# Gated recurrence: the low parts of weight units and head outputs formed on VectorE instead of GpSimd

## The chip, the core and the metric

The program runs on one core of a Trainium2 chip. The metric is the device time of one execution in microseconds (us). TensorE does the matrix products, VectorE and ScalarE the elementwise work, GpSimd a share of it, and SyncE issues the loads. In the profile these engines are called PE (its weight loads PEld), DVE, ACT, POOL and SP. L1494 is line 1494 of the kernel file.

## What is computed

A trunk of four layers, each a token mixer and a gated feed-forward block, on 528 positions of 1024 channels in float32. The change lies in the mixer of the second layer, a gated linear recurrence with 8 heads:

```python
def hgrn2_mixer(a, w_in, lb, g_o, w_o):
    q, f, i_in, g = jnp.split(a @ w_in, 4, axis=-1)
    q = jax.nn.silu(q)
    forget = lb + (1.0 - lb) * jax.nn.sigmoid(f)
    log_f = jnp.log(forget)
    k = 1.0 - forget
    o = gla_chunkwise(q, k, i_in, log_f, HGRN_CHUNK)   # per head, chunks of 16
    o = rms_norm(o, g_o) * jax.nn.silu(g)
    return o @ w_o
```

Every large product is made of float32 values that are cut in two: a high part x_hi (x rounded to the matrix type) and a low part x_lo = x - x_hi. Three products, hi·hi, hi·lo and lo·hi, are added up.

## The kernel before

**Weights come as a stream of units.** A unit is 128 x 1024 float32: eight 128 x 128 blocks, the weights of one tile of 128 output channels. SyncE loads unit u into slot u mod 4 of `raw`, ScalarE writes its high part into `wr` (`round_unit`, L208, counted by `hi_ready`), and GpSimd writes its low part (`split_unit`, L216, counted by `lo_ready`). TensorE waits on `lo_ready` before it multiplies with the unit (`project`, L238). The load of unit u+4 into the same slot waits for the low part of unit u. Rounding and splitting run 3 units ahead of TensorE (`AHEAD`).

**The mixer is a hand-written pipeline over heads.** A prologue projects head 0. A loop of 7 iterations then does the attention of head i (steps without a dash) mixed with the projections of head i+1 (steps with a dash), and an epilogue does the attention of head 7. Each engine walks the same list of steps in this order and does its own part of each:

```python
X_SEQ = ["VK", "M", "f'", "OM", ("S", 0), "e1'", "e2'", "q'", ("S", 1), ("O", 0), ("S", 2), ("O", 1), ("S", 3),
         "ri'", ("O", 2), ("O", 3), "sq", "rg'", "e3'", "e4'", "Q", "i'", "g'", "N", "F", "e5'"]
```

f', q', i', g' are the four projections of the next head; VectorE copies each out of PSUM (L1505). S and O are the scores and outputs of the four blocks of 128 positions: VectorE masks the scores (L1590), updates the state (L1594), reduces (L1600), and copies each output out of PSUM (L1606). e3' and e4' form the decayed queries and keys of the next head (L1494, the last levels of it with ScalarE, L1624). Q is the reciprocal root of the mean square of the head's output, twelve small dependent steps on VectorE (L277 to L293). N spreads it over the partitions by a small product (PE L260). F multiplies the output with its gate into `fac`, from which ScalarE writes the high part of the head's output into `hid` and GpSimd the low part (L1689); `hid` is read by the output projection behind the epilogue. e5' forms the next head's gate (L1494). VK transposes values and keys on TensorE (L1429, L1432), and waits until VectorE has copied out g'.

**PSUM has four tiles in a ring.** The product of tile g waits until tile g-4 was copied out (`tile_free`, an ordered count). So i' waits for VectorE's copy of O1. TensorE runs i' in two pieces, with O2 and O3 between them.

ScalarE rounds a unit at the steps f', q', ri' and rg'; GpSimd followed with its low part at the same steps, as soon as the high part stood.

Of the kernel before, what the change touches and what calls it, by code (L numbers as in the profile page):

```python
# [20 lines left out]
F32 = mybir.dt.float32  # L21
F32R = mybir.dt.float32r
ALU = mybir.AluOpType
# [14 lines left out]
AHEAD = 3  # L38
# [8 lines left out]
HEADS = 8  # L47
# [60 lines left out]
def trunk(nc, a, stages):  # L108
# [7 lines left out]
    with ctx:  # L116
        def sem(name):
            return ctx.enter_context(nc.semaphore(name))
# [19 lines left out]
        hid = sb("hid", [P, KT, 2, T], F32R)  # L138
# [24 lines left out]
        lo_ready = sem("lo_ready")  # L163
# [46 lines left out]
        def split_unit(pool, u0, i=0, per=0):  # L210

            if u0 >= n_units and not per:
                return
            s = u0 % RING
            pool.wait_ge(hi_ready, u0 + i * per + 1)
            pool.tensor_tensor(wr[:, s, 1].rearrange("p a b -> p (a b)"), raw[:, s, :],  # L216
                               wr[:, s, 0].rearrange("p a b -> p (a b)").bitcast(F32), ALU.subtract).then_inc(lo_ready, 1)
# [226 lines left out]
        def ffn_dve(dve, n, layer, u0, g0, last):  # L444
            norm_dve(dve, n, g0)
            gg = g0 + 1
            R = layer * (KT // 2)
            dve.wait_ge(convp_landed, 16 * (layer + 1))
            dve.wait_ge(pads, 1)
            with dve.Fori(0, KT // 2) as i:  # L450
                for j in range(2):
# [15 lines left out]
                    dve.wait_ge(up_dve.sem, up_dve.done(("conv", j, 1), R + i))  # L467
                    dve.wait_ge(up_act.sem, up_act.done(("silu", j), R + i))

# [832 lines left out]
        def hgrn(n, u0, g0):  # L1302
# [6 lines left out]
            b_ = {x: work[:, k] for k, x in enumerate(names)}  # L1309
# [32 lines left out]
            uO = u0 + 4 * HEADS  # L1342
            UNIT_OF = {"f": 0, "q": 1, "i": 2, "g": 3}
            SPLIT = 3
            ROUNDED = {"ri": "i", "rg": "g"}

            def walk(eng, project_, attend):

                for s, _, g in prologue:
                    project_(s, 0, 0, g)  # L1350
                with eng.Fori(0, HEADS - 1) as i:
                    for s, next_, g in body:
                        if next_:
                            project_(s, 1, i, g)
                        else:
                            attend(s, 0, i, g)
                for s, _, g in epilogue:
                    attend(s, HEADS - 1, 0, g)
# [11 lines left out]
                          ["vtm", "ktm", "om", ("mk", 0), ("at", 0), ("mk", 1), ("at", 1), ("mk", 2), ("at", 2),  # L1370
                           ("at", 3), "o3"] + [("f", s) for s in RSQRT[1:]] + ["gated"])
            a_act = Order(sem("hgrn_a_act"), ["vt", "sqo", "hi"])
            a_pool = Order(sem("hgrn_a_pool"), ["lo"], start=1)

            def pe_(pe):
                first_tiles_pe(pe, n, u0, g0)
# [77 lines left out]
                    mm.then_inc(a_pe.sem, a_pe.one(s))  # L1454

                walk(pe, proj, attend)
                pe.wait_ge(a_pool.sem, a_pool.done("lo", HEADS - 1))
                out_pe(pe, uO, gO, split_tiles(hid, range(HEADS)))

            def g_of(s, g):  # L1460
# [4 lines left out]
            def dve_(dve):  # L1465
# [34 lines left out]
                def proj(s, r, i, g):  # L1500
                    R = r + i
                    if s in UNIT_OF:
                        dst = {"f": "fg", "q": "qraw", "i": "vfm", "g": "graw"}[s]
                        dve.wait_ge(unit_done, u0 + 4 * r + UNIT_OF[s] + 1 + i * 4)
                        dve.tensor_tensor(halves(b_[dst]), tile(g), halves(rstd[:]), ALU.mult).then_inc(tile_free, 1)  # L1505
                    elif s == "e1":
                        dve.wait_ge(p_act.sem, p_act.done("sigf", R))
                        dve.tensor_scalar(b_["fg"], b_["fg"], lb1[:, bass.ds(R, 1)], lb[:, bass.ds(R, 1)], ALU.mult, ALU.add)\
                           .then_inc(p_dve.sem, p_dve.one("forget"))
                        dve.wait_ge(p_dve.sem, p_dve.done("forget", R))  # L1510
                        dve.tensor_scalar(b_["kk"], b_["fg"], -1.0, 1.0, ALU.mult, ALU.add)\
                           .then_inc(p_dve.sem, p_dve.one("k"))
                    elif s == "e2":
                        dve.wait_ge(p_act.sem, p_act.done("ln", R))
                        dve.tensor_tensor_scan(b_["G"], scan_mask, b_["fg"], 0.0, ALU.mult, ALU.add)\
                           .then_inc(p_dve.sem, p_dve.one("G"))
                        dve.wait_ge(p_dve.sem, p_dve.done("G", R))
                        Gv = b_["G"].rearrange("p (a b) -> p a b", b=C)
                        tt(b_["Et"].rearrange("p (a b) -> p a b", b=C), Gv[:, :, C - 1:C].broadcast_to([P, NC, C]), Gv,
                           ALU.subtract, "tail")  # L1520
                    elif s == "e3":
                        dve.wait_ge(p_act.sem, p_act.done("sigq", R))
                        tt(b_["qraw"], b_["qraw"], b_["sigq"], ALU.mult, "q")
                        dve.wait_ge(p_dve.sem, p_dve.done("q", R))
                        tt(b_["q16"], b_["qraw"], b_["E"], ALU.mult, "q16")
                        tt(b_["kinv"], b_["kk"], b_["Ei"], ALU.mult, "kinv")
                        tt(b_["kt16"], b_["kk"], b_["Et"], ALU.mult, "kt16")
                    elif s == "e5":
                        dve.wait_ge(p_act.sem, p_act.done("sigg", R))
                        tt(b_["gate"], b_["graw"], b_["sigg"], ALU.mult, "gate")  # L1530
                        dve.wait_ge(p_dve.sem, p_dve.done("gate", R))
                    elif s == "e4":
                        dve.tensor_copy(d16, b_["E"].rearrange("p (a b) -> p a b", b=C)[:, :, C - 1])\
                           .then_inc(p_dve.sem, p_dve.one("d16"))
                        dve.wait_ge(p_dve.sem, p_dve.done("d16", R))
                        pair = lambda d: d.rearrange("p (a b) -> p a b", b=2)
                        dd = [pair(d16[:, 1:33]), pair(d32), pair(d64)]
                        for name, src, dst in (("d32", dd[0], d32), ("d64", dd[1], d64), ("d128", dd[2], d128)):
                            tt(dst, src[:, :, 0], src[:, :, 1], ALU.mult, name)
                            dve.wait_ge(p_dve.sem, p_dve.done(name, R))  # L1540
                        for lv, (w, src, dst) in enumerate(((16, ("q16", "kt16"), ("q32", "k32")),
                                                            (32, ("q32", "k32"), ("q64", "k64")),
                                                            (64, ("q64", "k64"), ("q128", "k128")))):
                            nb = SEQ // (2 * w)
                            if lv:
                                dve.wait_ge(p_act.sem, p_act.done(src[1], R))
                                dve.wait_ge(p_dve.sem, p_dve.done(src[1], R))

                            tt(v(dst[0], w)[:, :, 1], v(src[0], w)[:, :, 1], dd[lv][:, :, 0:1].broadcast_to([P, nb, w]),
                               ALU.mult, dst[0])  # L1550
                            tt(v(dst[1], w)[:, :, 0], v(src[1], w)[:, :, 0], dd[lv][:, :, 1:2].broadcast_to([P, nb, w]),
                               ALU.mult, dst[1])

                def attend(s, r, i, g):
                    R = r + i
                    f = flat(g)
                    if s == "VK":
# [21 lines left out]
                           .then_inc(tile_free, 1)  # L1579
                        dve.wait_ge(tile_free, g + 1 + i * PER)  # L1580
                    elif s == "F":
                        dve.wait_ge(a_pool.sem, a_pool.done("lo", R) - 1)
                        tt(b_["fac"], b_["o"], b_["gate"], ALU.mult, "gated", a_dve)
                        dve.wait_ge(a_dve.sem, a_dve.done("gated", R))
                    elif s[0] == "S":
                        b = s[1]
# [15 lines left out]
                    else:  # L1602
                        b = s[1]
# [70 lines left out]
                out_act(act, n + 1, uO, gO)  # L1674

            def pool_(pool):
                pool.sem_inc(a_pool.sem, 1)

                def proj(s, r, i, g):
                    unit = ROUNDED[s] if r and s in ROUNDED else None if r and s in ROUNDED.values() else s  # L1680
                    if unit in UNIT_OF:
                        split_unit(pool, u0 + 4 * r + UNIT_OF[unit] + AHEAD, i, 4)

                def attend(s, r, i, g):
                    if s == "F":
                        pool.wait_ge(a_act.sem, a_act.done("hi", r + i))
                        hi = hid[:, bass.ds(r + i, 1), 0].rearrange("p a b -> p (a b)")
                        lo = hid[:, bass.ds(r + i, 1), 1].rearrange("p a b -> p (a b)")
                        pool.tensor_tensor(lo, b_["fac"], hi.bitcast(F32), ALU.subtract)\  # L1689
                            .then_inc(a_pool.sem, a_pool.one("lo"))  # L1690

                walk(pool, proj, attend)
                out_pool(pool, n + 1, uO)

            return {"pe": pe_, "dve": dve_, "act": act_, "pool": pool_}
# [1236 lines left out]
```

## Time and profile before

| what | value |
|---|---|
| median of 3 runs (lowest, highest) | 3009.21 us (3008.91 to 3011.17) |
| profiled execution, its own time | 3008.26 us |
| its span, first to last instruction | 3006.4 us |
| mean granted TensorE clock | 0.978 of full |
| loop of the recurrence over heads, between the first and the last N step | 780.2 to 1007.2 us of the span |

The profiled execution is 0.95 us below the median of the runs. One iteration of the loop takes 37.6 us (N of one head starts at 894.38 us, of the next at 931.99). The rows that the prediction reads stand further down.

### The profile page before, as it was taken

To read this page: it belongs to the slowest core of one execution; us is meant where nothing else is said; L and a number is where in the kernel's file an instruction comes from. 1 tells how busy PE (TensorE), PEld (TensorE's weight loads), DVE (VectorE), ACT (ScalarE), POOL (GpSimd) and SP (SyncE) were. 2 spreads that over 40 slices of the span, in tenths; PEclk is the share of its full clock that TensorE was granted. 3 is DMA by queue.
4 is the path that set the end of the run, shared out by engine and by line. 5 is a ranking of instruction groups with operands and counts; after the bars stand their busy time and mean duration, and the time that the engine had idled before them with its cause. 6 is when DMAs were issued, how large, how long until landed. Compare 5 with 4: busy or idle time off the path is not lost. (4 is left out here: it accounts for less than half of the span.)

```text
span 3006.4 us, 57896 instructions
## 1 busy us (share of the span) xinstructions
PE 2855.1 (95%) x23020; PEld 2699.8 (90%) x23020; DVE 1935.6 (64%) x2426; ACT 902.8 (30%) x1356; POOL 1310.1 (44%) x592
## 2 busy tenths in 40 slices
PE   8999999998999799998878999999999999999999
PEld 7878999998888799998868999999989888899987
DVE  5444788814777558888797588871343535788840
ACT  5443222323333232222164322232212212322221
POOL 3111456643222146554533455664324333356563
PEclk9999999999999899999979999999999999999999
DMA  3101222332111122222300222233322122122232
GB/s 127 43 29 36 77 88 86 98 105 86 49 56 56 40 74 90 84 90 82 118 2 16 92 77 86 89 105 98 111 78 93 57 86 77 50 81 87 86 110 84
DMA packets 65553, 231.47 MB, mean 77 GB/s; under 512 B 8048, under 2 KB 8816, under 8 KB 64912
## 3 DMA queue, kind: packets, MB, share of 16 engines
q1 hardware_dynamic: 62784, 222.56, 23.1%
q10 hardware_dynamic: 2640, 7.02, 0.7%
q8 instruction: 102, 1.67, 0.2%
q14 instruction: 27, 0.22, 0.0%
HBM read 227.45 MB, written 2.10 MB: 76 GB/s over the span
## 5 line engine op out<-in xcount | busy, mean ns | idle before, releaser
L216 POOL TENSOR_TENSOR wr<-raw,wr 128x1024 fp32r<-128x1024 f32 x416 | 1093.2, 2632 | 1269.3 <-ACT wr L208 1268.6
L238 PE MATMUL ps<-xs,wr 128*128 128x264 f32 x12864 | 1596.6, 285 | 34.4 <-POOL wr L216 26.2
L238 PEld LDWEIGHTS ps<-xs,wr 128*128 128x128 f32 x12864 | 1567.0, 188 | 55.1 <-issue 35.2
L238 PE MATMUL ps<-hid,wr 128*128 128x264 f32 x5376 | 662.2, 285 | 18.5 <-POOL wr L216 11.4
L238 PEld LDWEIGHTS ps<-hid,wr 128*128 128x128 f32 x5376 | 657.5, 190 | 22.1 <-POOL wr L216 13.4
L208 ACT ACTIVATE wr<-raw 128x1024 fp32r<-128x1024 f32 x416 | 434.0, 1049 | 422.1 <-PE ps L238 349.2
L465 DVE SCALAR_TENSOR_TENSOR scr<-ub,convp,scr 128x528 f32<-128x528 f32 x176 | 463.9, 2636 | 24.0 <-DVE scr L462 0.5
L541 POOL TENSOR_TENSOR hid<-scr,hid 128x528 f32 x88 | 137.2, 1559 | 222.6 <-ACT hid L506 222.6
L462 DVE SCALAR_TENSOR_TENSOR scr<-ub,convp,scr 128x528 f32<-128x528 f32 x176 | 205.1, 1165 | 26.6 <-DVE scr L459 17.5
L503 ACT ACTIVATE scr<-scr 128x528 f32<-128x528 f32 x88 | 56.9, 646 | 412.1 <-DVE scr L465 412.1
L506 ACT ACTIVATE hid<-scr 128x528 f32 x88 | 56.8, 646 | 404.4 <-DVE scr L471 404.4
L485 DVE TENSOR_TENSOR h<-ps,h 128x528 f32<-128x528 f32 x24 | 17.0, 707 | 193.2 <-PE ps L238 192.9
L459 DVE TENSOR_SCALAR scr<-ub,convp 128x528 f32<-128x528 f32 x176 | 97.6, 555 | 48.0 <-DVE ub L456 48.0
L225 PE MATMUL ps<-hid,wr 128*128 128x512 f32 x528 | 122.5, 393 | 1.6 <-POOL wr L216 1.6
L456 DVE TENSOR_TENSOR ub<-ps,rstd 128x528 f32<-128x528 f32 x176 | 122.8, 697 | 0.9 <-DVE rstd L327 0.9
L225 PEld LDWEIGHTS ps<-hid,wr 128*128 128x128 f32 x528 | 98.9, 188 | 24.9 <-POOL wr L216 2.9
L1624 ACT ACTIVATE work<-work 128x528 f32<-128x528 f32 (+2 forms) x120 | 57.6, 517 | 168.6 <-DVE work L1505 77.3
L369 DVE SCALAR_TENSOR_TENSOR xs<-h,gains,xs 128x528 fp32r<-128x528 f32 x56 | 71.0, 1275 | 24.5 <-ACT xs L353 23.4
L353 ACT ACTIVATE xs<-h,gains 128x528 fp32r<-128x528 f32 x56 | 40.9, 736 | 145.0 <-DVE h L485 68.0
L344 DVE TENSOR_TENSOR sqsum<-sqsum,scr 128x528 f32<-128x528 f32 x64 | 68.9, 1077 | 8.3 <-ACT scr L361 6.4
L482 DVE TENSOR_TENSOR h<-ps,h 128x512 f32<-128x512 f32 x8 | 5.5, 691 | 106.5 <-PE ps L225 106.5
L471 DVE TENSOR_TENSOR scr<-scr 128x528 f32<-128x528 f32 x88 | 62.3, 708 | 17.5 <-DVE scr L465 14.7
(286 smaller groups left out, 2236.0 us busy)
## 6 DMA issues: line engine op xcount, KB each, us to landing
raw<-in_stream SPq DMA_DIRECT2D x416, 512.0 KB, 3.5
work<-in_ret_tab ACTq DMA_DIRECT2D x4, 1056.0 KB, 5.9
h<-in_h SPq DMA_DIRECT2D x8, 264.0 KB, 5.8
out<-h SPq DMA_DIRECT2D x8, 256.0 KB, 4.2
work<-in_s_b ACTq DMA_DIRECT2D x1, 512.0 KB, 3.6
work<-in_s_c ACTq DMA_DIRECT2D x1, 512.0 KB, 4.7
convp<-in_convp ACTq DMA_DIRECT2D x4, 88.0 KB, 2.2
work<-in_mla_tab ACTq DMA_DIRECT2D x1, 264.0 KB, 2.5
```

What stands on the lines that cost most here:

```text
L208: act.activation(wr[:, s, 0].rearrange("p a b -> p (a b)"), raw[:, s, :], ACT.Copy).then_inc(hi_ready, 1)
L216: pool.tensor_tensor(wr[:, s, 1].rearrange("p a b -> p (a b)"), raw[:, s, :], wr[:, s, 0].rearrange("p a b -> p (a b)").bitcast(F32), ALU. ...
L225: mm = pe.matmul(out[:, 0:SEQ], wr[:, slot, w, k], x[k][v][:, META:T], start=start and k == 0 and p == 0, stop=stop and k == len(x) - 1 an ...
L238: mm = pe.matmul(out[:, q], wr[:, slot, w, b0 + k], x[k][v][:, q * HALF:(q + 1) * HALF], start=start and k == 0 and p == 0, stop=stop and ...
L344: dve.tensor_tensor(sqsum[:], sqsum[:], scr[:, 2 + m % 2], ALU.add)\
L369: eng.scalar_tensor_tensor(xs[:, m + 4 * i, 1], h[:, m + 4 * i], gain_of(n, m, i), xs[:, m + 4 * i, 0].bitcast(F32), ALU.mult, ALU.subtrac ...
L456: dve.tensor_tensor(halves(ub[:, s, 2:]), tile(gg + q), halves(rstd[:]), ALU.mult)\
L459: dve.tensor_scalar(scr[:, s], ub[:, s, 2:], cp(2), cp(3), ALU.mult, ALU.add)\
L462: dve.scalar_tensor_tensor(scr[:, s], ub[:, s, 1:T + 1], cp(1), scr[:, s], ALU.mult, ALU.add)\
L465: dve.scalar_tensor_tensor(scr[:, s], ub[:, s, 0:T], cp(0), scr[:, s], ALU.mult, ALU.add)\
L471: dve.tensor_tensor(scr[:, 3], scr[:, 2], scr[:, 1], ALU.mult)\
L541: pool.tensor_tensor(lo, scr[:, 3], hi.bitcast(F32), ALU.subtract)\
```

## The change

VectorE takes over the low parts inside the recurrence. GpSimd still splits the first four units (`u0 + 3` to `u0 + 6`) in the prologue, then waits until all units up to the output projection's first three are split, and goes on with the rest. In each of the 7 iterations VectorE splits four units, one each behind the steps S2, O3, Q and the gate of e5', and forms the low part of the head's output at the end of e5', in the epilogue behind F. The waits of GpSimd's old part go; `a_pool` becomes `a_low`.

```diff
                         tt(b_["gate"], b_["graw"], b_["sigg"], ALU.mult, "gate")
                         dve.wait_ge(p_dve.sem, p_dve.done("gate", R))
+                        if not r:
+                            dve.wait_ge(lo_ready, u0 + 4 + AHEAD)
+                        else:
+                            split_unit(dve, u0 + 4 * r + UNIT_OF["g"] + AHEAD, i, 4)
+                            low(i)
...
+                def low(R):
+                    dve.wait_ge(a_act.sem, a_act.done("hi", R))
+                    hi = hid[:, bass.ds(R, 1), 0].rearrange("p a b -> p (a b)")
+                    lo = hid[:, bass.ds(R, 1), 1].rearrange("p a b -> p (a b)")
+                    dve.tensor_tensor(lo, b_["fac"], hi.bitcast(F32), ALU.subtract).then_inc(a_low.sem, a_low.one("lo"))
+
+                SPLIT_BEHIND = {("S", 2): "f", ("O", 3): "q", "Q": "i"}
+
                 def attend(s, r, i, g):
+                    attend_(s, r, i, g)
+                    if not r and s in SPLIT_BEHIND:
+                        split_unit(dve, u0 + 4 + UNIT_OF[SPLIT_BEHIND[s]] + AHEAD, i, 4)
+                    if r and s == "F":
+                        low(r)
...
                     elif s == "F":
-                        dve.wait_ge(a_pool.sem, a_pool.done("lo", R) - 1)
                         tt(b_["fac"], b_["o"], b_["gate"], ALU.mult, "gated", a_dve)
...
             def pool_(pool):
-                pool.sem_inc(a_pool.sem, 1)
-                def proj(s, r, i, g):
-                    unit = ROUNDED[s] if r and s in ROUNDED else None if r and s in ROUNDED.values() else s
-                    if unit in UNIT_OF:
-                        split_unit(pool, u0 + 4 * r + UNIT_OF[unit] + AHEAD, i, 4)
-                def attend(s, r, i, g):
-                    if s == "F":
-                        pool.wait_ge(a_act.sem, a_act.done("hi", r + i))
-                        hi = hid[:, bass.ds(r + i, 1), 0].rearrange("p a b -> p (a b)")
-                        lo = hid[:, bass.ds(r + i, 1), 1].rearrange("p a b -> p (a b)")
-                        pool.tensor_tensor(lo, b_["fac"], hi.bitcast(F32), ALU.subtract)\
-                            .then_inc(a_pool.sem, a_pool.one("lo"))
-                walk(pool, proj, attend)
+                for k in range(4):
+                    split_unit(pool, u0 + k + AHEAD)
+                pool.wait_ge(lo_ready, uO + AHEAD)
                 out_pool(pool, n + 1, uO)
```

Three places of VectorE's queue in the loop show where the new instructions stand. In these rows `wr<-raw,wr 128x1024` is a unit's split, REGISTER_ALU computes the value of a wait, and the lines behind the change are some 20 higher than before.

The first place is step S2 (mask, state, reduce) and the copy of O1 behind it. Before:

```order
L1590 TENSOR_TENSOR scr<-ps,work 128x512
L1593 REGISTER_ALU
L1594 SCALAR_TENSOR_TENSOR work<-work,scr,ps 128x128
L1596 REGISTER_ALU
L1600 TENSOR_REDUCE scr<-scr 128x128
L1605 REGISTER_ALU
L1606 COPY work<-ps 128x128
```

Now, in the same place of VectorE's queue:

```order
L1611 TENSOR_TENSOR scr<-ps,work 128x512
L1614 REGISTER_ALU
L1615 SCALAR_TENSOR_TENSOR work<-work,scr,ps 128x128
L1617 REGISTER_ALU
L1621 TENSOR_REDUCE scr<-scr 128x128
L215 REGISTER_ALU
L216 TENSOR_TENSOR wr<-raw,wr 128x1024
L1626 REGISTER_ALU
L1627 COPY work<-ps 128x128
```

A split stands between the reduction of S2 and the copy that frees the PSUM tile of O1.

The second place is the copies of O2 and O3 and the four products of e3' on VectorE. Now:

```order
L1627 COPY work<-ps 128x128
L1626 REGISTER_ALU
L1627 COPY work<-ps 128x128
L215 REGISTER_ALU
L216 TENSOR_TENSOR wr<-raw,wr 128x1024
L1522 REGISTER_ALU
L1494 TENSOR_TENSOR work<-work 128x528
L1524 REGISTER_ALU
L1494 TENSOR_TENSOR work<-work 128x528 x3
```

Before, the copy of O3 was followed by L1522 and the products at once.

The third place is the end of the iteration on VectorE: the last step of Q (L293), the copies of i' and g' (L1505), N's product, F and the gate. Before:

```order
L293 SCALAR_TENSOR_TENSOR work<-work 128x132
L1504 REGISTER_ALU
L1505 TENSOR_TENSOR work<-ps,rstd 128x528
L1504 REGISTER_ALU
L1505 TENSOR_TENSOR work<-ps,rstd 128x528
L1577 REGISTER_ALU
L1578 SCALAR_TENSOR_TENSOR work<-work,scr,ps 128x528
L1580 REGISTER_ALU
L1494 TENSOR_TENSOR work<-work 128x528
L1584 REGISTER_ALU
L1529 REGISTER_ALU
L1494 TENSOR_TENSOR work<-work 128x528
```

Now VectorE's queue begins this stretch so:

```order
L293 SCALAR_TENSOR_TENSOR work<-work 128x132
L215 REGISTER_ALU
L216 TENSOR_TENSOR wr<-raw,wr 128x1024
L1504 REGISTER_ALU
L1505 TENSOR_TENSOR work<-ps,rstd 128x528 x2
```

And it ends so, from the gate to the loop's branch:

```order
L1494 TENSOR_TENSOR work<-work 128x528
L1531 REGISTER_ALU
L215 REGISTER_ALU
L216 TENSOR_TENSOR wr<-raw,wr 128x1024
L1561 REGISTER_ALU
L1564 ISA
L1564 TENSOR_TENSOR hid<-work,hid 128x528
```

A split stands between the root and the copies of i' and g', another one and the head's low part stand behind the gate, where the iteration ended before.

## Rows read from the trace of the kernel before

**Rows 1.** The page: busy time, share and instructions of each engine.

```profile
PE 2855.1 (95%) x23020; PEld 2699.8 (90%) x23020; DVE 1935.6 (64%) x2426; ACT 902.8 (30%) x1356; POOL 1310.1 (44%) x592
```

**Rows 2.** Windows: start:end, length, busy us of each engine, PEclk, DMA share, GB/s.

```profile
780.00:784.00 4.00, 3.82 (x18) 3.37 (x18) 3.17 (x6) 0.99 (x2) 0.00 (x0) 0.57 0.00 0
893.00:931.00 38.00, 34.02 (x278) 32.35 (x278) 28.21 (x61) 14.70 (x23) 10.87 (x5) 1.00 0.18 55
1012.00:1045.00 33.00, 21.90 (x131) 20.31 (x132) 14.55 (x35) 2.26 (x4) 3.84 (x3) 0.69 0.05 16
1572.00:1582.00 10.00, 9.93 (x196) 9.66 (x200) 9.94 (x12) 7.22 (x22) 3.79 (x6) 0.83 0.02 3
```

**Rows 3.** Waits, 742 to 1012 us: who waited <- for whom, us, times, longest.

```profile
PE ps L260 <- DVE work L293: 16.6, 7, 2.4
...
PE ps L238 <- DVE work L1606: 4.4, 7, 0.6
```

**Rows 4.** Timeline, one iteration at the copy of O1: start, length, instruction, idle before.

```profile
915.93 0.28 DVE L1606 COPY work<-ps 128x128 f32<-128x128 f32 x1
...
916.27 2.46 PE L238 MATMUL ps<-xs,wr 128*128 128x264 f32 x18 [0.64 <-DVE work L1606]
```

**Rows 5.** Timeline, the same iteration from e3' to the next VK.

```profile
919.86 2.68 DVE L1494 TENSOR_TENSOR work<-work 128x528 f32<-128x528 f32 x4
...
923.29 0.76 DVE L1494 TENSOR_TENSOR work<-work,scr 128x256 f32<-128x256 f32 x2
...
924.24 1.46 ACT L1624 ACTIVATE work<-work 128x256 f32<-128x256 f32 x4
924.42 2.40 POOL L216 TENSOR_TENSOR wr<-raw,wr 128x1024 fp32r<-128x1024 f32 x1 [5.69 <-ACT wr L208]
925.07 3.16 DVE L1494 TENSOR_TENSOR work<-work,scr 128x256 f32<-128x256 f32 x4 [1.02 <-ACT work L1624]
...
928.15 0.29 DVE L277 TENSOR_SCALAR work<-ps 128x132 f32<-128x132 f32 x1
...
931.85 1.31 DVE L1505 TENSOR_TENSOR work<-ps,rstd 128x528 f32<-128x528 f32 x2
...
931.99 1.17 PE L260 MATMUL ps<-work,pick 128*128 128x132 f32 x8 [2.38 <-DVE work L293]
...
933.22 0.66 PE L1429 MATMUL ps<-ident,work 128*128 128x128 f32 x4
```

**Rows 6.** Single lines, 742 to 1012 us: duration ns min/median/max, first and last start.

```profile
L1494 DVE TENSOR_TENSOR work<-work x50: 697/707/2431, 742.9 to 1010.0; 128x528 f32<-128x528 f32 x50
L1494 DVE TENSOR_TENSOR work<-work,scr x42: 410/421/2032, 771.5 to 1003.0; 128x256 f32<-128x256 f32 x42
...
L290 DVE TENSOR_TENSOR work<-work x21: 295/295/296, 777.5 to 1006.5; 128x132 f32<-128x132 f32 x21
```

**Rows 7.** Timeline at the next copy of f' by VectorE.

```profile
903.11 0.71 DVE L1505 TENSOR_TENSOR work<-ps,rstd 128x528 f32<-128x528 f32 x1 [3.53 <-PE ps L238]
```

**Rows 8.** Timeline, epilogue: head 7's VK and OM, its low part, the output projection.

```profile
1011.21 0.69 DVE L1559 COPY scr<-ps 128x512 f32<-128x512 f32 x1 [0.46 <-ACT work L1624]
...
1012.51 0.45 PE L1440 MATMUL ps<-ub,work 16*128 16x16 f32 x2 [2.56 <-DVE ub L1564]
...
1035.13 1.32 POOL L1689 TENSOR_TENSOR hid<-work,hid 128x528 fp32r<-128x528 f32 x1 [22.93 <-ACT hid L1624]
...
1036.51 25.69 PE L238 MATMUL ps<-hid,wr 128*128 128x264 f32 x198 [3.68 <-POOL hid L1689]
```

**Rows 9.** Timeline of PE: N and f' of two heads, and a wait in the third mixer.

```profile
780.18 1.80 PE L260 MATMUL ps<-work,pick 128*128 128x132 f32 x8 [2.38 <-DVE work L293]
...
784.18 1.00 PE L238 MATMUL ps<-xs,wr 128*128 128x264 f32 x6
...
934.60 3.66 PE L238 MATMUL ps<-xs,wr 128*128 128x264 f32 x28
...
1569.42 0.63 PE L1796 MATMUL ps<-ident,work 128*128 128x128 f32 x4 [1.61 <-POOL work L2018]
```

More of the change, by code:

```diff
@@ L1372, in hgrn @@
             a_act = Order(sem("hgrn_a_act"), ["vt", "sqo", "hi"])
-            a_pool = Order(sem("hgrn_a_pool"), ["lo"], start=1)
+            a_low = Order(sem("hgrn_a_low"), ["lo"])
             def pe_(pe):
@@ L1456, in pe_ @@
                 walk(pe, proj, attend)
-                pe.wait_ge(a_pool.sem, a_pool.done("lo", HEADS - 1))
+                pe.wait_ge(a_low.sem, a_low.done("lo", HEADS - 1))
                 out_pe(pe, uO, gO, split_tiles(hid, range(HEADS)))
@@ L1552, in proj, with attend_ @@
                                ALU.mult, dst[1])
-                def attend(s, r, i, g):
+                def low(R):
[4 more added lines that the diff above has]
+                SPLIT_BEHIND = {("S", 2): "f", ("O", 3): "q", "Q": "i"}
+                def attend(s, r, i, g):
+                    attend_(s, r, i, g)
[3 more added lines that the diff above has]
+                        low(r)
+                def attend_(s, r, i, g):
                     R = r + i
```

## Prediction

> **What bounds the kernel now.** I read the page first, then the windows, the waits, the timeline of one iteration, and last the durations of single lines. On the page TensorE is busy 95% of the span, VectorE 64% and GpSimd 44% [rows 1]: VectorE seems to have room. The windows of the recurrence say the same, 28.2 of 38 us in one iteration, against 34.0 for TensorE [rows 2]. But shares don't tell when VectorE is free. The waits do: in the seven iterations TensorE waits 7 times, 16.6 us in all, for the root (L293) before N, and 7 times, 4.4 us in all, for the copy of O1 (L1606) before i' [rows 3]. So at two places of each head VectorE already comes last, and work put ahead of these two lengthens the iteration.
>
> The timeline shows both. VectorE's copy of O1 starts at 915.93, as soon as the reduction before it is over; TensorE starts i' when that copy has ended [rows 4]. Further on VectorE runs from 919.86 almost without a pause through e3', e4', the root and the copies of i' and g' to 933.16 (931.85 plus 1.31), and TensorE starts VK at 933.22 [rows 5].
>
> **What one split costs.** The trace has no 128x1024 subtraction on VectorE, so it is estimated from float32 tensor-tensor instructions there: 0.295 us for 132 elements, 0.707 us for 528 [rows 6]. That is 1.04 ns for each element more, so 0.707 + 496 x 1.04 ns = 1.22 us. Neighbours overlap a little: four of 528 take 2.68 us from first start to last end [rows 5], which is 0.66 us from start to start, 0.05 less than one takes alone; across the reduction and copy of O1 it is some 0.1. An inserted split therefore adds about 1.14 us. The bounds are 0.71 us (the 528-element instruction itself; nothing less, since the split has more elements) and 2.4 us (what GpSimd takes [rows 5]). I take 1.14, since size is all that differs from the first row.
>
> **Change by change, in one iteration.** *Split behind S2.* It stands between the reduction and the copy of O1. TensorE already waits 0.64 us for that copy [rows 4], so the whole 1.14 us goes on the path; the wait becomes 1.78 us. What follows on VectorE and TensorE up to O3 moves by the same amount.
>
> *Split behind O3.* It delays e3' and the first level of e4' by 1.14 us. The second level waited until 925.07 for ScalarE, 1.02 us after the first had ended at 924.05 (923.29 plus 0.76) [rows 5]; ScalarE's copies have their own start at 924.24, behind its rounding, and don't move. So the second level starts at 924.05 + 1.14 + 0.04 = 925.23 instead of 925.07, and only 0.16 us of the split shows. If that cover were gone it would be 1.14.
>
> *GpSimd's split taken away.* At the second level GpSimd's split runs from 924.42 to 926.82, and one VectorE instruction of 256 elements takes 2.03 us, where the median is 0.42 [rows 5, 6]. The four instructions of the two levels take 3.16 us in place of about 0.34 x 3 + 0.42 = 1.45. Without GpSimd's work the second level starts at 925.23 and ends at 925.98, ScalarE's copies between the levels (two of about 0.36 us, from 925.28 on) end at 926.00, the third level runs from 926.10 to 926.87, where it ended at 928.23 before. The root comes 1.36 us earlier, and TensorE's wait for it shrinks from 2.38 to 1.02 us.
>
> The Trainium skill, page "SBUF — State Buffer", section "SBUF: two separate sides", gives a reason: VectorE instructions with two SBUF inputs and GpSimd instructions exclude each other for a whole instruction. The trace agrees: the long instruction ends at 927.10, 0.28 us behind GpSimd's. By that rule the sum stands as it is; without it the 1.36 us would not come, which is a rival below.
>
> *Split behind the root.* It delays the copies of i' and g' by 1.14 us, and VK waits for the copy of g'. Together: VK starts 1.36 - 1.14 = 0.22 us earlier than it would, and TensorE waits 1.02 us before N and about 1.2 us behind it.
>
> *Split and low part behind the gate.* 1.14 + 0.66 us more on VectorE before VK's copy, less 0.46 us in which it waited for ScalarE there [rows 8]. VectorE then sat idle 3.53 us until TensorE had finished f' [rows 7]; that hides it. If f' were shorter by 2.2 us it would cost.
>
> *Loads and roundings.* The unit that is split behind S2 is the one needed soonest: g' of the same iteration uses it, behind the whole of i'. The other three are used in the next iteration. ScalarE's rounding of a unit's successor in the same slot comes an iteration later still, which leaves its load many times what it needs. So neither TensorE, ScalarE nor SyncE's queue gets a new wait from the later low parts; if one did, it would show as TensorE waiting for L216 on VectorE.
>
> One iteration: 1.14 - 0.22 = 0.92 us longer; seven: 6.4 us. In the epilogue the last iteration's split and low part have no f' to hide behind: VK's copy at 1011.21 comes 1.2 us later, and TensorE, which already waits 2.56 us for what follows it, waits 1.2 us more. The last low part takes 0.71 us on VectorE in place of 1.32 on GpSimd, which TensorE waited for: 0.6 us less [rows 8]. The prologue is as before. The sum without the clock is 6.4 + 1.2 - 0.6 = +7.0 us.
>
> **The clock.** TensorE's granted clock was 1.00 (2.4 GHz) in the iteration shown, 0.57 in the 4 us behind the first N, and 0.69 in the epilogue, with stretches at half (1.2 GHz) [rows 2]. The first N fell behind the same wait of 2.38 us that cost the shown one nothing [rows 5, 9]. In the third mixer a wait of 1.61 us was followed by 0.83 over 10 us [rows 2, 9]. A fall costs, from N's start to f', 784.18 - 780.18 = 4.00 us in place of 934.60 - 931.99 = 2.61, so 1.4 us [rows 5, 9]. After the change each head has a wait of 1.78 us at O1 in place of 0.64, and two of 1.0 and 1.2 us around N in place of one of 2.38. The number of new falls lies between none and two a head, 0 to 19.6 us. The wait at O1 is as long as the one in the third mixer that was followed by a fall, but the trace also has longer ones without; I take a fall in every second head, 3.5 x 1.4 = 4.9 us.
>
> Against the profiled execution's own 3008.26 us: 3008.26 + 7.0 + 4.9 = 3020.2. The runs' median lies 0.95 us higher: 3021 us.
>
> **Rivals.** *A, the clock holds.* The seven heads stay at 2.4 GHz. For it: six of the seven waits of 2.38 us cost no fall. Time: 3009.2 + 7.0 = 3016.
>
> *B, the clock falls in nearly every head, in some twice.* For it: the 1.61 us row. About ten falls, 14 us: 3030 us.
>
> *C, the relief does not come.* If the 2.03 us instruction is long for a reason that stays, the root comes 0.16 us later rather than 1.36 earlier, an iteration is 1.14 + 0.16 + 1.14 = 2.44 us longer: 17.1 + 0.6 = 17.7, so 3027 us. Against it: the instruction ends just behind GpSimd's, and the same lines without GpSimd take 0.42.
>
> *D, not slower: the split is short.* With s for what a split adds, an iteration changes by s at O1 and by s - 1.52 at the copies of i' and g' (the relief without the 0.16). That is nothing at s = 0.76 and a gain below it; at s = 0.71, the lower bound, 7 x -0.1 is about -0.7 us: 3009 us, no change. Faster than that by 6 us needs s below 0.35, where no row of that type with as many elements comes. Against it: time per element is even between 132 and 528.
>
> **How the numbers follow.** The forecast (falls in some heads) has 30%, A 28, B 30, C 6, D 6. The forecast stands at its own time, 3021, with a range of 3018 to 3025. Both neighbours are to be held, so the whole range goes from 3013 (A with 3 us for a shorter split) to 3032 (B with 2 us more). 0.2% is 6 us, about what a measurement of this kernel can tell from no change, so slower begins at 3015. The forecast, B and C are beyond it, and some 60% of A: 82% slower. D and the rest of A are no change: 14%. Faster is left with 4%.
>
> **What would show it.** In the profile of the changed kernel: L216 on VectorE at about 1.22 us, 28 times; the longest 256-element instruction of e4' at 0.42 us in place of 2.03; TensorE's wait for the copy of O1 at about 1.8 us a head, for the root at about 1.0, and a new one of about 1.2 before VK for the copy of g'; no wait of TensorE for L216; 38.5 us an iteration where the clock is 1.00, about 1.4 more where it falls. The forecast is wrong if the split takes under 0.8 or over 1.5 us, if TensorE's wait at O1 does not grow by the split's length, or if the granted clock in the loop stays at 1.00 throughout (then A) or falls in every iteration (then B).

## The result, and the profile after

The changed kernel takes 3022.09 us (median of 20 runs, 3015.97 to 3027.87), the kernel before on the same chips 3008.95 us (20 runs, 3003.67 to 3018.26). The ratio is 1.0045, 95% interval 1.0038 to 1.0052: slower by 13 us. The prediction was 3021 us.

The page of the changed kernel, busy time by engine, answers to [rows 1]. GpSimd lost 36 instructions and 77 us, VectorE gained 36 and only 25.5, though it does the same subtractions. By the prediction's amounts, 28 splits at 1.14 and 8 low parts at 0.66 us add 37 us, and 7 times 1.6 us of one long instruction went (next view), which leaves about 26:

```profile
PE 2860.8 (95%) x23020; PEld 2704.3 (90%) x23020; DVE 1961.1 (65%) x2462; ACT 902.7 (30%) x1356; POOL 1233.0 (41%) x556
```

The durations of single lines on VectorE, from the views of L216 and of L1494 (742 to 1030 us), answer to [rows 6]; columns are min/median/max in ns, first and last start:

```profile
L216 DVE TENSOR_TENSOR wr<-raw,wr x28: 1207/1218/1226, 764.3 to 1022.1; 128x1024 fp32r<-128x1024 f32 x28
...
L1494 DVE TENSOR_TENSOR work<-work,scr x42: 416/422/427, 775.5 to 1013.3; 128x256 f32<-128x256 f32 x42
```

A split takes 1.218 us, and the longest 256-element instruction of e4' is 0.427 us, where it was 2.032.

TensorE's waits in the loop (742 to 1030 us; total, times, longest) answer to [rows 3]:

```profile
PE ps L238 <- DVE work L1627: 12.4, 7, 1.8
...
PE ps L1429 <- DVE work L1505: 8.5, 7, 1.3
...
PE ps L260 <- DVE work L293: 7.4, 7, 1.1
```

The wait for the copy of O1 (now L1627) grew from 4.4 to 12.4 us, the wait for the root fell from 16.6 to 7.4, and a wait of 8.5 us before VK is new. TensorE never waits for L216 on VectorE.

The timeline of one iteration at the copy of O1 and from e3' to VK answers to [rows 4, 5]:

```profile
844.48 1.22 DVE L216 TENSOR_TENSOR wr<-raw,wr 128x1024 fp32r<-128x1024 f32 x1
845.61 0.29 DVE L1627 COPY work<-ps 128x128 f32<-128x128 f32 x1
...
845.95 2.46 PE L238 MATMUL ps<-xs,wr 128*128 128x264 f32 x18 [1.76 <-DVE work L1627]
...
849.55 1.22 DVE L216 TENSOR_TENSOR wr<-raw,wr 128x1024 fp32r<-128x1024 f32 x1
...
854.11 1.56 DVE L1494 TENSOR_TENSOR work<-work,scr 128x256 f32<-128x256 f32 x4
...
856.51 0.29 DVE L277 TENSOR_SCALAR work<-ps 128x132 f32<-128x132 f32 x1
...
860.21 1.22 DVE L216 TENSOR_TENSOR wr<-raw,wr 128x1024 fp32r<-128x1024 f32 x1
860.35 1.17 PE L260 MATMUL ps<-work,pick 128*128 128x132 f32 x8 [1.05 <-DVE work L293]
861.35 1.32 DVE L1505 TENSOR_TENSOR work<-ps,rstd 128x528 f32<-128x528 f32 x2
...
862.72 1.11 PE L1429 MATMUL ps<-ident,work 128*128 128x128 f32 x4 [1.20 <-DVE work L1505]
```

Each of the three exposed splits is seen with what it does: the first stands ahead of the copy that TensorE waits 1.76 us for; the second is followed by four instructions of e4' at an even pace; the third runs beside N's product and ahead of the copies of i' and g', so that VK, which waits for the copy of g', starts 1.20 us after that product has ended.

The windows of three iterations, with the granted clock in the third column from the end, answer to [rows 2]. A fall, here and below, is a stretch of a few us in which the granted clock is at half (1.2 GHz):

```profile
782.00:822.00 40.00, 35.47 (x279) 33.54 (x279) 31.27 (x64) 14.70 (x23) 0.00 (x0) 0.96 0.16 52
822.00:860.00 38.00, 33.82 (x278) 32.16 (x277) 30.78 (x63) 14.70 (x23) 0.00 (x0) 1.00 0.17 55
860.00:900.00 40.00, 35.46 (x278) 33.52 (x278) 31.34 (x64) 14.70 (x23) 0.00 (x0) 0.96 0.16 52
```

The same 278 or 279 products take 35.47 us of TensorE where the clock was 0.96 and 33.82 where it was 1.00. From N to N the iterations take 40.06, 38.54, 39.99, 38.54, 40.01 and 38.54 us, in turn with a fall of the clock and without.

### The profile page after: what moved, and what is told of

The parts are those of the page before. It is cut to its first block and busy times, and to the rows that moved or that the text cites. A ratio compares the mean times of both kernels' runs of the same rounds, so it can differ in the third digit from the quotient of the medians.

```text
span 3019.3 us, 57867 instructions
## 1 busy us (share of the span) xinstructions
PE 2860.8 (95%) x23020; PEld 2704.3 (90%) x23020; DVE 1961.1 (65%) x2462; ACT 902.7 (30%) x1356; POOL 1233.0 (41%) x556
## 5 line engine op out<-in xcount | busy, mean ns | idle before, releaser
L216 POOL TENSOR_TENSOR wr<-raw,wr 128x1024 fp32r<-128x1024 f32 x388 | 1026.4, 2650 | 1443.9 <-ACT wr L208 1443.4
```

## The experiments

All are timed in 5 rounds beside the kernel before; ratios are to it.

**GpSimd's split at another step, no work on VectorE.** In the kernel before, GpSimd's loop gets:

```diff
                     unit = ROUNDED[s] if r and s in ROUNDED else None if r and s in ROUNDED.values() else s
+                    if r and unit == "g":
+                        unit = None
+                    if r and s == "e5":
+                        unit = "g"
```

> The kernel before, with one change: GpSimd's split of the unit that ScalarE rounds at rg' is moved from rg' to e5', behind the head's low part. VectorE gets no work. My theory (that split held up one VectorE instruction of e4' by 1.6 us, on the way to the root): the longest 256-element L1494 falls from 2.03 to 0.42 us, TensorE's wait for the root from 2.38 to about 0.9 us, an iteration from 37.6 to 36.1 us; seven times 1.5 is 10.5 us less, and the clock's fall behind the first N (1.4 us) goes as well: about 2997 us. Rival C (that instruction is long for a reason that stays): no change, 3009 us.

Measured: 2994.65 us, ratio 0.9949 (0.9936 to 0.9961), faster than both kernels. The view of L1494 (742 to 1002 us):

```profile
L1494 DVE TENSOR_TENSOR work<-work,scr x46: 418/422/428, 742.0 to 992.4; 128x256 f32<-128x256 f32 x46
```

Its waits of TensorE in the same stretch:

```profile
PE ps L260 <- DVE work L293: 5.4, 7, 0.8
PE ps L238 <- DVE work L1606: 4.5, 7, 0.6
```

The long instruction is gone, the wait for the root is 0.78 us in place of 2.38, an iteration takes 36.01 us in place of 37.61, and the first N has no fall behind it. GpSimd still makes every split, so what cost the time was when it made this one. At its new place (from 893.5 us in one iteration) VectorE mostly waits or reads PSUM, and none of its instructions beside it is longer than in the kernel before. Of the 12.9 us by which the profiled span is shorter, 10.9 lie between the first N and the last. Rival C has fallen.

**The split behind S2 moved.** In the changed kernel:

```diff
-                SPLIT_BEHIND = {("S", 2): "f", ("O", 3): "q", "Q": "i"}
+                SPLIT_BEHIND = {"M": "f", ("O", 3): "q", "Q": "i"}
```

> The changed kernel, with the split that stands behind S2 moved behind the three copies of M, where VectorE waits for f'. My theory: TensorE's wait for the copy of O1 goes from 1.77 back to 0.64 us, the waits around N stay at 1.05 and 1.2 us, an iteration without a fall of the clock goes from 38.54 to 37.4 us: 8 us less, 3014 us, some more if fewer heads fall. Rival (the split behind S2 lies beside other work and the loss is all behind the root): no change, 3022 us.

Measured: 3007.92 us, ratio 1.0002 (0.9993 to 1.0011). Its waits of TensorE, 742 to 1012 us:

```profile
PE ps L1429 <- DVE work L1505: 8.5, 7, 1.3
...
PE ps L260 <- DVE work L293: 7.5, 7, 1.1
PE ps L238 <- DVE work L1627: 4.4, 7, 0.6
```

The wait at O1 is back at 0.63 us, the other two are as they were, and iterations without a fall take 37.4 us. That is the 1.14 us of one split. The median is 6 us below what I expected; fewer falls are part of it (two iterations of six in the profile, 40.27 and 38.95 us), but the profiled run took 3015.88 us, 8 us above the median, so how many falls a usual run has is not seen. The iteration of 40.27 us also shows that a fall can cost twice as much: there the clock stayed at half from about 818.3 to 825.1 us, and 2.8 us were lost.

**The split behind the root moved.** In the changed kernel:

```diff
                         else:
+                            split_unit(dve, u0 + 4 * r + UNIT_OF["i"] + AHEAD, i, 4)
                             split_unit(dve, u0 + 4 * r + UNIT_OF["g"] + AHEAD, i, 4)
                             low(i)
...
-                SPLIT_BEHIND = {("S", 2): "f", ("O", 3): "q", "Q": "i"}
+                SPLIT_BEHIND = {("S", 2): "f", ("O", 3): "q"}
```

> The changed kernel, with the split that stands behind the root moved to the end of e5', ahead of the split there. My theory: TensorE's wait of 1.2 us before VK goes down to at most 0.2, the waits at O1 (1.77) and before N (1.05) stay, an iteration without a fall goes from 38.54 to 37.4 us: 8 us less; and since falls came behind the pair of waits around N, three or four of them go too, 1.45 us each: about 3009 us. Rival (falls come from the wait at O1): 3014 us with as many falls as before. Rival (the split behind the root is hidden by N's product): no change, 3022 us.

Measured: 3009.01 us, ratio 1.0002 (0.9993 to 1.0011), the time that was expected. Its waits of TensorE, 738 to 1010 us:

```profile
PE ps L238 <- DVE work L1628: 12.4, 7, 1.8
PE ps L260 <- DVE work L293: 7.5, 7, 1.1
...
PE ps L1429 <- DVE work L1505: 0.2, 1, 0.2
```

The wait before VK is gone, every iteration takes 37.4 us, and between the first and last N there is no fall, although the wait of 1.77 us at O1 stands seven times. One fall came behind it, ahead of the first N. So in this execution the wait at O1 was followed by one fall, and the falls of the loop went when the pair around N went. The medians don't bear out that the falls hang on the pair: the run before this one kept the pair, also saved one split a head, and took about the same time (3007.92 us), with the same mean granted clock (0.978, median of 11 runs each), and the profiled execution here is the fastest of its 11. That part of the theory is seen in one execution and is not shown.

**Both moved, all low parts on VectorE.** The two edits above together.

> The changed kernel with both edits of the two runs before: the split behind S2 moved behind M, the split behind the root moved to the end of e5'. All low parts still on VectorE. My theory: no split stands on TensorE's path any more and GpSimd's hold-up of e4' is gone, so an iteration takes 37.6 - 1.36 = 36.2 us, at most 0.3 more because the wait for f' (3.53 us) is now nearly full (three splits and a low part); no falls in the loop. Seven times 1.4 us less than before, the first fall gone, 0.6 us more in the epilogue: about 2999 us. Rival (it is work on VectorE as such that costs, wherever it stands): above 3009 us.

Measured: 3001.58 us, ratio 0.9974 (0.9964 to 0.9984): faster than before, with 28 splits and 8 low parts on VectorE. Its waits of TensorE, 738 to 1001 us:

```profile
PE ps L260 <- DVE work L293: 7.4, 7, 1.1
...
PE ps L238 <- DVE work L1628: 4.4, 7, 0.6
```

An iteration takes 36.28 us, without falls. The rival, that it is the work as such that costs, has fallen: VectorE has the room, at two other places.

**The wait before VK filled.** In the changed kernel, on TensorE ahead of the wait for the copy of g':

```diff
+                        if not r:
+                            spread_pe(pe, g, rstd[:, 0:QUARTER])
                         pe.wait_ge(tile_free, g - 1 + i * PER)
```

> The changed kernel, with one more product of N's shape and length (1.17 us, a spread of a root that is not needed, into the tile that VK then overwrites) ahead of TensorE's wait for the copy of g'. It adds work in a wait of 1.2 us and takes nothing away. My theory of the clock: TensorE is not idle there any more, the falls behind N go, all iterations take 38.5 us, 3 to 4 x 1.45 us less: about 3017 us. Rival (the longer iterations have another cause than the clock, or the falls come from the wait at O1): 3022 us, or a little more for the added work.

Measured: 3020.21 us, ratio 1.0042 (1.0029 to 1.0056). In the loop of this execution only the last of six iterations has a fall (40.14 us, the others 38.54 to 38.59), behind the wait at O1, where none was expected; and the median is hardly below the changed kernel's. I ran it again beside that one.

> The changed kernel as it is, for comparison on the same chip with the one that fills the wait before VK: 3022 us, with three to five falls of the clock in the loop.

> The kernel that fills the wait before VK once more, beside the changed kernel. If the falls behind N are worth 1.45 us each and nothing else changes: 4 us below the changed kernel. Rival (what the loop gains is lost behind it): the same time as the changed kernel, within 2 us, though the loop is shorter.

Measured: the changed kernel 3019.50 us, ratio 1.0034 (1.0021 to 1.0048), the filled one 3024.26 us, ratio 1.0054 (1.0039 to 1.0068). The windows of the filled one:

```profile
784.00:823.00 39.00, 34.99 (x287) 33.33 (x287) 31.79 (x65) 14.70 (x23) 0.00 (x0) 1.00 0.16 54
823.00:863.00 40.00, 36.44 (x286) 34.78 (x286) 31.20 (x64) 14.70 (x23) 0.00 (x0) 0.96 0.17 52
...
902.00:942.00 40.00, 36.37 (x288) 34.71 (x287) 31.22 (x64) 14.69 (x23) 0.00 (x0) 0.96 0.16 52
```

The added work costs nothing where the clock holds (38.55 us). But here two iterations have a fall (40.13 and 40.11), now behind the wait at O1. The changed kernel beside it has three of six (39.95, 39.96, 39.96), like the first time. So with that wait filled the falls stood behind another one, and no gain in the whole time is to be seen. The rival of the second run was right that what the loop gains (234.5 us against 235.5) does not reach the total; that came out 5 us above the changed kernel's, more than the 2 us it allowed, with intervals that overlap. That a fall is worth 1.4 to 1.5 us is read from iterations side by side; that it can be won back in this way is not shown.

**A further step behind the first.** On top of the first experiment, VectorE copies O1 in step S2 between the state's update and the reduction, no longer behind the reduction:

```diff
                                .then_inc(tile_free, 1)
+                            if b == 2:
+                                copy_out(1, g_of(("O", 1), g), R)
                             dve.wait_ge(a_dve.sem, a_dve.done(("mk", b), R))
...
-                    else:
-                        b = s[1]
+                    elif s[1] != 1:
+                        copy_out(s[1], g, R)
...
```

> The kernel before with GpSimd's split moved to e5', and in step S2 the copy of O1 put between the state's update and the reduction. It takes the reduction (about 1.0 us) out of TensorE's wait for that copy. My theory: the wait of 0.64 us goes, the rest moves with it, an iteration goes from 36.0 to 35.4 us, 4.5 us less than without it: about 2990 us. Rival (another chain takes the wait's place, since O2 needs the same reduction): 2995 us.

Measured: 2987.52 us, ratio 0.9938 (0.9924 to 0.9952). Its waits of TensorE, 735 to 987 us:

```profile
PE ps L260 <- DVE work L293: 5.4, 7, 0.8
PE ps L1406 <- DVE ub L1602: 3.6, 7, 0.5
```

The wait for the copy of O1 is no longer in the list, and an iteration takes 35.23 us, 0.78 less than without it. This is the fastest version of the study; against the first experiment the intervals overlap, so that it beats that one is shown by the iterations and not by the ratios.

## Why the prediction was right, point by point

- **A split's cost.** Estimated 1.22 us from two sizes, measured 1.218. Put in front of the copy of O1 it lengthened TensorE's wait from 0.64 to 1.76 us, 1.12 against the 1.14 predicted.
- **The split behind O3 is nearly hidden.** The second level of e4' follows the first at once (four instructions in 1.56 us), where VectorE waited 1.02 us for ScalarE before. What shows is 0.27 us rather than 0.16: an iteration takes 36.28 us with all low parts on VectorE and the two splits on TensorE's path moved, and 36.01 where GpSimd makes them, later.
- **GpSimd's split held VectorE up.** 2.03 us became 0.42, in the changed kernel and in the one where GpSimd only splits later. The relief is 1.6 us (2.38 to 0.78 us in the first experiment) where 1.52 were taken, which nearly makes up for the 0.11 us more of the split behind O3: for the wait for the root 1.02 us were predicted, 1.05 measured. GpSimd's split does not hold up everything beside it: in the kernel before the mask, which reads one input from PSUM, takes 0.68 us beside a split (914.09) and 0.69 without one (905.05). The Trainium skill (page "SBUF — State Buffer", section "SBUF: two separate sides") states that a VectorE instruction with two SBUF inputs and a GpSimd instruction that reads SBUF exclude each other for a whole instruction. This case agrees: the trace with GpSimd's split at e5' shows the instruction at 0.43 us at most.
- **The split behind the root.** A wait of about 1.2 us before VK was predicted, 1.20 measured; moved away, it is gone.
- **The end of the iteration is covered.** VectorE's wait for f', 3.53 us in [rows 7], is 2.27 us now:

```profile
910.21 0.71 DVE L1505 TENSOR_TENSOR work<-ps,rstd 128x528 f32<-128x528 f32 x1 [2.27 <-PE ps L238]
```

- **One iteration.** 0.92 us longer predicted, 38.54 - 37.61 = 0.93 measured.
- **The epilogue.** +1.2 and -0.6 us were predicted. Its timeline answers to [rows 8]:

```profile
1023.88 0.69 DVE L1581 COPY scr<-ps 128x512 f32<-128x512 f32 x1
...
1025.17 0.57 PE L1440 MATMUL ps<-ub,work 16*128 16x16 f32 x2 [2.75 <-DVE ub L1586]
...
1047.32 0.71 DVE L1564 TENSOR_TENSOR hid<-work,hid 128x528 fp32r<-128x528 f32 x1 [0.78 <-ACT hid L1645]
...
1048.08 4.33 PE L238 MATMUL ps<-hid,wr 128*128 128x264 f32 x18 [3.09 <-DVE hid L1564]
```

  TensorE's wait for the low part fell from 3.68 to 3.09 us, the 0.6. From the last N of the loop to that of the epilogue it is 25.46 us, where it was 23.52: 1.9 more. The prediction has 2.3 there: the 1.2, and the 1.14 of the seventh iteration's split behind the root, which it counted in the iteration but which stands behind the loop's last N. Both came: VK starts 1.14 us later behind N (2.46 us, where it was 1.32), and the product behind VK's copies (PE L1440) another 1.29 us later. From there to N it is 17.72 us in place of 18.22, at a mean granted clock of 0.79 in place of 0.69, which gives 0.5 back.
- **The clock.** The one soft term: 3.5 falls of 1.4 us were taken, between bounds of 0 and 14. Up to the last N the profile of the changed kernel has one fall ahead of the first N and three behind it, against the one of the kernel before; in the epilogue both kernels have two. A fall costs 40.0 - 38.54 = 1.46 us, so the three more falls are 4.4 us. That more time was spent at half is not peculiar to this execution: the mean granted clock was 0.9765 (median of its 20 runs), and where it ran once more beside the kernel before, 0.977 (6 runs) against 0.979 (17 runs). The count was near, but that was luck: it was set inside the bounds, and nothing in the prediction leads to it. The place was half wrong. I took the 1.78 us at O1 as the likely cause, and most falls came with the two shorter waits around N. Neither A nor B came: every second iteration fell.

The profiled executions differ by 3019.3 - 3006.4 = 12.9 us in span: 1.6 up to the first N, 8.7 from there to the last N of the loop (six times 0.93, three falls of 1.46, less the one fall of before), 1.9 in the epilogue up to N, -0.6 from there to the output projection, and 1.3 behind it, where nothing was changed. The forecast was 11.9. Without the 1.3 and the 4.4 us of falls about 7.1 us are left, where the prediction had 7.0.

Rival D would have needed a split of less than 0.76 us, and C a long instruction that stays; neither is in the trace.

## What to carry to other kernels

A free share of an engine's time is no place to put work: look for what the slow engine waits for last, and ask of each place in the queue whether such a wait stands behind it. Here the same four splits on VectorE cost 13 us at the places chosen and, with two of them moved, left the kernel 7.5 us faster than before, since GpSimd was out of VectorE's way. And where an instruction is far longer than its neighbours of the same size, look at what the other engine does at that moment: moving GpSimd's split by a few steps, with no work moved between engines, gained 14 us.

## What was not expected of the hardware

The granted clock fell to half behind two waits of 1.05 and 1.20 us with 1.17 us of products between them in every second iteration of the changed kernel, in both of its profiled executions. When the second wait was filled, it fell behind a single one of 1.77 us that cost nothing in the loop of the third experiment. In the kernel before it fell behind one of seven waits of 2.38 us. So no one of these waits decides it by its length, and what does is open.

The part behind the mixer, the same instructions in all kernels, took between 1969 and 1976 us from the start of the output projection to the end in the profiled executions (1969.9 before, 1971.2 after, 1975.5 with the split behind M, 1976.4 with the filled wait). That is half of the change's whole effect. The longer ones had more time at half clock there (88 us in the one of 1975.5, 79 in that of 1969.9), and single runs of one kernel, up to 15 us apart, go the same way: beside the first experiments the kernel before took 3006.03 us at a mean granted clock of 0.980 and 3015.08 at 0.977.
